# A two-layer hybrid decoder on eight cores: convolution taps by a table of positions, group 0's x added into the feed-forward's buffer, w_in reloaded block by block

## The diff under test

The units of a group move a little from "K" to "C1". In groups 0 to 2 a table gives the number of taps that have to be done at each position; missing ones are run there. Group 0's x + projection is written to `XF` instead of `XM`, and its norm reads it there; its store to `xm` and piece 0's load are left out, and group 2's x is loaded as soon as group 0's additions are done. The second layer's `Win` blocks 2 to 6 are each loaded behind the last use in group 8, instead of together after the last of them.

```diff
-WEIGHT = [2, 2, 2, 2, 2, 2, 2, 2, 2, 2, 2, 2, 5, 3, 3, 2]
+WEIGHT = [2, 2, 2, 2, 2, 2, 2, 2, 2, 2, 2, 2, 4, 4, 3, 2]
+def loads(t, k):
+    return slotuse(t, k) - (1 if t < 2 else 0)
+def stored(m):
+    return m // 2 + m % 2
+        def xmix(m, tt):
+            return XF[:, tt, :] if m == 0 else XM[m % 2][:, tt, :]
...
 # SyncE, load_x(m)
-                if m >= 2:
-                    sp.wait_ge(S.xms[s], 16 * (m // 2))
+                if m == 2:
+                    sp.wait_ge(S.d_wo, 2 * TI(1))
+                if m > 2:
+                    sp.wait_ge(S.xms[s], 16 * stored(m - 2))
                     sp.wait_ge(S.d_xn, NC(qn2(m - 2) + 1))
...
-                store_x(m)
-                if ending(m) == 0:
-                    load_xf(0)
+                if m > 0:
+                    store_x(m)
...
 # VectorE, wo(m): the residual addition of the output projection
+                if m == 0:
+                    dve.wait_ge(S.p_sel, 4)
...
-                        x = XM[m % 2][:, tt, half * 512:(half + 1) * 512]
-                        dve.tensor_tensor(out=x, in0=ps[bank_wo(m, 2 * tt + half)][:], in1=x, op=ALU.add).then_inc(S.d_wo, 1)
+                        h = slice(half * 512, (half + 1) * 512)
+                        dve.tensor_tensor(out=xmix(m, tt)[:, h], in0=ps[bank_wo(m, 2 * tt + half)][:], in1=XM[m % 2][:, tt, h], op=ALU.add
+                                          ).then_inc(S.d_wo, 1)
...
+            TAPS = dict(C1=4, C2=8, D=12, A3=16, A4=20, N2=24, A5=28, A6=33, A7=38, A8=43, A9=46, N1=48, A1=53, A2=58)
+            def even(m, pos):
+                if m is not None and m < 3:
+                    some_taps(m, max(0, TAPS[pos] + 62 * m - taps[0]))
...
                 units(units_at(m, "A3"), m, 3)
+                even(m, "A3")
                 norm_x(m - 1, qn2(m - 1), 1)
                 cx(m)
                 units(units_at(m, "A4"), m, 9)
+                even(m, "A4")
...
 # GpSimd
+            def next_win(m, sem_done, j):
+                if m == 8:
+                    pool.wait_ge(sem_done[0], sem_done[1])
+                    load_win(1, (j,))
             for m in range(NM):
-                for pos in ("A3", "A4", "N2", "A5", "A6"):
-                    units(units_at(m, pos))
+                units(units_at(m, "A3"))
+                next_win(m, (S.p_c, 9), 2)
+                units(units_at(m, "A4"))
+                next_win(m, (S.p_x, 9), 3)
+                units(units_at(m, "N2"))
+                units(units_at(m, "A5"))
+                next_win(m, (S.p_v, 17), 4)
+                units(units_at(m, "A6"))
                 vpow(m)
                 units(units_at(m, "A7"))
                 units(units_at(m, "A8"))
+                next_win(m, (S.p_u, 18), 5)
...
                 units(units_at(m, "A9"))
-                if m == 8:
-                    pool.wait_ge(S.p_b, m + 1)
-                    load_win(1, (2, 3, 4, 5, 6))
+                next_win(m, (S.p_b, 9), 6)
```

More of the change, by code:

```diff
@@ L570, in load_xf @@
             def load_xf(k):
-                if k == 0:
+                if k == 1:
                     sp.wait_ge(S.spill, 16 * 3)
-                for m in range(max(last_group(k) - 1, 0), last_group(k) + 1):
-                    sp.wait_ge(S.xms[m % 2], 16 * (m // 2 + 1))
+                for m in range(max(last_group(k) - 1, 1), last_group(k) + 1):
+                    sp.wait_ge(S.xms[m % 2], 16 * stored(m))
                 for t in range(NTF[k]):
@@ L1079, in norm_sq @@
                         act.wait_ge(S.d_wo, 2 * TI(m) + 2 * tt + 2)
-                    ins = act.activation(out=xn[:, tt, :], in_=XM[m % 2][:, tt, :], func=AF.Square, scale=1.0 / 32.0,
+                    ins = act.activation(out=xn[:, tt, :], in_=xmix(m, tt) if q == qn2(m) else XM[m % 2][:, tt, :], func=AF.Square, scale=1.0 / 32.0,
                                          accum_out=nst[:, q % 2, 0, tt:tt + 1])
@@ L1345, in norm_x @@
                 for tt in range(nt(m)):
-                    dve.scalar_tensor_tensor(out=xn[:, tt, :], in0=XM[m % 2][:, tt, :], scalar=nst[:, q % 2, 2, tt:tt + 1], in1=gb[i][:],
+                    dve.scalar_tensor_tensor(out=xn[:, tt, :], in0=xmix(m, tt) if i == 1 else XM[m % 2][:, tt, :], scalar=nst[:, q % 2, 2, tt:tt + 1], in1=gb[i][:],
                                              op0=ALU.mult, op1=ALU.mult).then_inc(S.d_xn, 1)
@@ L1529, in f2 @@
                 if b == 0 and half == 0:
-                    dve.wait_ge(S.xfl[t], 16 * slotuse(t, k))
+                    if k == 0:
+                        dve.wait_ge(S.d_wo, 2 * TI(1))
+                    else:
+                        dve.wait_ge(S.xfl[t], 16 * loads(t, k))
                 if b > 0:
@@ L1601, in vector_engine @@
                 units(units_at(m, "A4"), m, 9)
+                even(m, "A4")
                 convc(m, 0)
                 units(units_at(m, "N2"), m, 9)
+                even(m, "N2")
                 vstat(m, 0)
                 units(units_at(m, "A5"), m)
+                even(m, "A5")
                 if nt(m) == 2:
@@ L1608, in vector_engine @@
                 units(units_at(m, "A6"), m)
+                even(m, "A6")
                 convc(m, 1)
                 units(units_at(m, "A7"), m)
+                even(m, "A7")
                 vnorm(m)
@@ L1613, in vector_engine @@
                 units(units_at(m, "A8"), m)
+                even(m, "A8")
                 yc(m)
                 units(units_at(m, "A9"), m)
+                even(m, "A9")
                 if m + 1 < NM:
@@ L1620, in vector_engine @@
                 units(units_at(m, "N1"), m, 0)
+                even(m, "N1")
                 ya(m, 1)
@@ L1623, in vector_engine @@
                     units(units_at(m, pos), m)
+                    even(m, pos)
                 units(units_at(m, "K"), m)
@@ L1637, in vector_engine @@
                 units(at_c1, nx)
+                even(nx, "C1")
                 units(units_at(m, "C2"), nx, 9)
+                even(nx, "C2")
                 wo(m)
                 units(units_at(m, "D"), nx, 9)
+                even(nx, "D")
             units(units_at(NM, "A3"), None)
```

## The program it belongs to

```python
for l in range(2):
    h = rmsnorm(x, norm1_g[l])                     # D_MODEL 1024
    z = h @ w_in[l]                                # 2304 columns, split in seven
    u, v = gelu(za_u), layernorm(gelu(za_v))
    ya = u * (tril(W_s) v + bias)                  # in chunks of 128 positions, 8 heads
    glu = zb_a * sigmoid(zb_g)
    yb = silu(layernorm(causal_dwconv(glu, 31 taps) + b_conv_b))   # 256 channels
    yc = zc_b * causal_dwconv(zc_c * zc_x, 3 taps)
    x = x + concat(ya, yb, yc) @ w_out[l]
    h = rmsnorm(x, norm2_g[l])
    x = x + square(relu(h @ w_ff1[l])) @ w_ff2[l]  # 1024 -> 4096 -> 1024
y = rmsnorm(x, norm_f_g)
```

## The kernel as it stood

| | before |
|---|---|
| three runs, us | 1557.91, 1696.0, 1781.34 (median 1696.0) |
| profiled execution, us | 1559.55 |
| its span on the slowest core (core 5), us | 1557.9 |
| spans of the eight cores, us | 1540.9 to 1557.9 |
| PE busy | 1448.2 us, 93% |
| DVE / ACT / POOL busy | 63% / 41% / 18% |
| mean DMA rate | 145 GB/s |
| software queue (weights) | 131.09 MB, 59.1% of the 16 engines |
| chain of waits, by engine | PE 76%, DMA 9%, issue 5%, DVE 5%, ACT 2% |

### Profiler output for the unedited kernel

How to read it: one execution, slowest core, us unless ns; L and a number is a source line. 1 busy time by engine, 2 the same in 40 slices (tenths; PEclk the granted TensorE clock), 3 DMA queues, 4 the chain that set the end, 5 groups by cost and what they waited for, 6 DMA issues and landing times.

```text
span 1557.9 us, 29685 instructions; the slowest of 8 cores (1540.9 to 1557.9 us)
## 1 busy us (share of the span) xinstructions
PE 1448.2 (93%) x9434; PEld 883.2 (57%) x9434; DVE 980.3 (63%) x2124; ACT 632.4 (41%) x1316; POOL 287.6 (18%) x432
## 2 busy tenths in 40 slices
PE   5678878999999999898999999999998999989997
PEld 4445646567665655555656565656555555545553
DVE  3885768688774755665777675767666673643213
ACT  2224424445343524524435334425335234344343
POOL 5201211122111121310211111111112111112111
PEclk9788989999999999999999999999999999999999
DMA  9998979856797677999666598555567666569982
GB/s 169 182 193 116 184 121 220 157 89 143 129 211 143 123 111 166 167 215 223 139 93 128 84 222 173 126 82 123 76 155 195 118 111 93 102 129 231 143 128 76
DMA packets 168905, 225.43 MB, mean 145 GB/s; under 512 B 7118, under 2 KB 141490, under 8 KB 168754
## 3 DMA queue, kind: packets, MB, share of 16 engines
q0 software_dynamic: 135232, 131.09, 59.1%
q1 hardware_dynamic: 33522, 92.44, 17.8%
HBM read 310.72 MB, written 43.84 MB: 228 GB/s over the span
## 4 chain that ended last, share of the span: by engine, by line
PE 76%; DMA 9%; issue 5%; DVE 5%; ACT 2%; POOL 1%; DVEq 0%; SPq 0%; ACTq 0%; POOLq 0%
PE ps L985 26%; PE ps L1000 26%; PE ps L711 10%; PE ps L914 8%; DMA W<-w_ff 4%; PE ps L765 3%; DMA Win<-w_in 2%; PE ps L820 1%; DMA XM<-xin 1%; DVE acc L1333 1%; DVE xn L1346 1%; DMA hd<-uv 1%; DMA xm<-XM 1%; PE ps L898 0%; DVE XF L1534 0%
## 5 line engine op out<-in xcount | busy, mean ns | idle before, releaser
L985 PE MATMUL ps<-h2T,W 128*128 128x384 bf16 (+1 forms) x3328 | 512.8, 310 | 20.9 <-ACT rlt L1218 12.1
L1000 PE MATMUL ps<-W,aT 128*128 128x512 bf16 x2176 | 493.0, 381 | 3.4 <-DVE XF L1534 2.2
L985 PEld LDWEIGHTS ps<-h2T,W 128*128 128x128 bf16 x3328 | 325.8, 99 | 178.2 <-issue 32.3
L1333 DVE SCALAR_TENSOR_TENSOR acc<-G,cA,acc 128x256 f32<-128x256 f32 x960 | 401.9, 479 | 0.8 <-issue 0.3
L1534 DVE TENSOR_TENSOR XF<-ps,XF 128x512 f32<-128x512 f32 x272 | 187.8, 690 | 285.6 <-PE ps L1000 285.0
L1000 PEld LDWEIGHTS ps<-W,aT 128*128 128x128 bf16 x2176 | 211.6, 98 | 243.2 <-issue 10.3
L1218 ACT ACTIVATE rlt<-ps 128x384 bf16<-128x384 f32 (+1 forms) x416 | 186.9, 450 | 373.9 <-PE ps L985 372.4
L1674 POOL DMA_DIRECT2D W<-w_ff x224 | 172.2, 772 | 783.5 <-PE ps L1000 421.6
L711 PE MATMUL ps<-hT,Win 128*128 128x256 bf16 (+1 forms) x2016 | 236.7, 273 | 5.8 <-ACT hT L1093 3.1
L711 PEld LDWEIGHTS ps<-hT,Win 128*128 128x128 bf16 x2016 | 192.3, 100 | 47.7 <-issue 9.9
L1233 ACT ACTIVATE aT<-rlt 128x384 bf16<-128x384 bf16 (+1 forms) x416 | 194.8, 475 | 0.0
(11 more groups left out here) (121 smaller groups left out, 717.0 us busy)
## 6 DMA issues: line engine op xcount, KB each, us to landing
W<-w_ff POOLq DMA_DIRECT2D x224, 512.0 KB, 8.7
XF<-xm SPq DMA_DIRECT2D x34, 512.0 KB, 11.3
xm<-XM SPq DMA_DIRECT2D x16, 1024.0 KB, 4.7
xf<-XF SPq DMA_DIRECT2D x17, 512.0 KB, 8.6
y<-XF SPq DMA_DIRECT2D x17, 512.0 KB, 5.0
XM<-xin SPq DMA_DIRECT2D x8, 1024.0 KB, 10.1
XM<-xf SPq DMA_DIRECT2D x8, 1024.0 KB, 7.6
hd<-uv SPq DMA_DIRECT2D x11, 512.0 KB, 8.3
```

Of the source, the lines that this page charges most:

```text
L985: ins = pe.matmul(ps[u % 2][:, 0:n], lhsT=W[uh][:, c, hc % 4 * 128:(hc % 4 + 1) * 128], rhs=h2T[:, t0:t0 + n_t, c, :], start=(c == 0), sto ...
L1000: ins = pe.matmul(ps[2 + u % 2][:], lhsT=aT[:, c, t * 128:(t + 1) * 128], rhs=W[2 + half][:, c, :], start=(c == 0), stop=(c == 7))
L1333: ins = dve.scalar_tensor_tensor(out=dst, in0=src, scalar=bcw(l, k, c), in1=dst, op0=ALU.mult, op1=ALU.add)
```

## Expected

TensorE was taken as close to full except in the first 330 us and around the turn to the second layer, where it waits. Savings of 4.8 + 2 + 6 + 2 + 2 = 17 us from 1558 gave 1541 us, range 1524 to 1562.

## Timing with the edit

Run time went down by 0.9%.

| | before | after |
|---|---|---|
| median of all runs, us | 1631.56 (6 runs) | 1546.2 (6 runs) |
| lowest run, us | 1557.91 | 1543.4 |
| ratio after / before, 95% interval | | 0.991 (0.9894 to 0.9927) |
| profiled execution, us | 1559.55 | 1551.22 |
| its span on the slowest core, us | 1557.9 (core 5) | 1549.6 (core 3) |

The medians hold runs in which one die went slower; the ratio leaves those out. It says 0.9% faster, 14 us of 1558 (0.009 x 1558), with an interval of 11 to 17 us.

What follows compares the result with a forecast made beforehand.

Steps and rivals of the forecast that it cites:

- Taps moved ahead of the transposes that wait for them: Groups 1 and 2: taps run in VectorE's gaps before the transposes of acc, which wait 8.2 us in one group; 6 us.
- Group 0's store of x leaves the chain: Group 2's x loads some 12 us earlier, so TensorE's largest wait for the feed-forward squares goes; 4.8 us.
- 1 MB of store and 1 MB of load less: Group 0's store and the load of XF go, while a feed-forward weight load costs TensorE 3.1 us; 2 us.
- More feed-forward units behind C1 cover the wait for tcp in the first groups: Weights K 4, C1 4 put units later to cover TensorE's wait for tcp, 8.4 us in four groups; 2 us.
- w_in in blocks: Second layer: w_in blocks start earlier, less heaped before a feed-forward load that costs TensorE 4.8 us; 2 us.
- The wait for xn stays: First 330 us: transposes' wait for xn, 14.0 us in 15 pieces, is unchanged, as VectorE has the same multiplies.
- The way to a slower kernel: Taps delay norm multiplies and feed-forward additions, xn wait doubles (+14 us), only the store's 4.8 us is saved; about 1567 us.

## Review

### Why the direction and the sum held, and three of the five terms did not

The kernel became 0.9% faster, 14 us of 1558 (interval 11 to 17 us), and the profile's slowest span went from 1557.9 to 1549.6 us. The main cause is the table of taps: put alone into the kernel before, it gave a ratio of 0.9959 (0.9928 to 0.999), 6.4 us, and shortened the stretch from group 1's to group 2's output projection from 69.7 to 64.0 us in the median of the cores, as in the full change. The second is the blockwise load of the second layer's w_in: alone 0.9978 (0.9968 to 0.9989), 3.4 us. The prediction had said 17 us from five terms, 1541 us. That its sum came near is luck: two terms that it gave 8 us measured 9.8 us together, and three that it gave 8.8 us measured nothing that can be told from none.

- *Taps moved ahead of the transposes that wait for them, 6 us.* Right: 6.4 us. Eighteen taps (7.20 us) in one heap became 2, and TensorE's wait fell from 8.2 to 1.9 us, of which some 2 us returned as waits for the norm's output.
- *Group 0's store of x leaves the chain, so group 2's x comes 12 us earlier and TensorE's wait of 4.8 us for the squares is gone.* This is the step that failed. The load was indeed issued 13.8 us earlier and the wait was gone on six of the eight cores, but the edit alone measured 1.001 (0.9989 to 1.0031). The prediction took the wait that ended last as the price of the load, and did not look at what VectorE did meanwhile: it waited only 2.4 us for that norm. ScalarE started on x 10 us earlier, VectorE's multiply behind it only 3.4 us earlier, as VectorE's queue (taps of group 1 and small norm work) was the next limit. With group 1's taps cut to 8 columns the kernel took 1561.35 us and with the store removed as well 1551.14 us: the same edit was then worth 10 us.
- *1 MB of store and 1 MB of load less, 2 us.* Not seen: they are part of the same edit, whose whole was nil. The wait for weights that it was priced by, 3.1 us, stood on one core of the kernel before (at most 0.2 us on the others); with the 2 MB gone one core still waited 4.0 us.
- *More feed-forward units behind C1 cover the wait for tcp in the first groups, 2 us.* Missed. That wait stayed (8.4 to 9.4 us by core before, 8.6 to 9.8 us after). The two weights alone measured 0.9994 (0.9974 to 1.0014), which leaves room for 4 us at most; what they shortened was the stretch from group 9's to group 10's output projection, from 78.0 to 76.5 us, a place the prediction did not name.
- *w_in in blocks, 2 us.* Right in its mechanism and too small: 3.4 us. The prediction read the wait for W on the slowest core, 4.8 us; on other cores it was up to 8.9 us, followed by a granted clock of 0.78, where 16 matmuls took 5.28 us for 2.77. With the blocks the longest wait of any core was 3.8 us, and 4.1 us in the full change.
- *The wait for xn stays.* Not quite: it was 14.0 us on the slowest core before and after, but that core ran at a lower granted clock after (0.80 from 140 to 220 us). The median of the eight cores grew from 14.0 to 15.6 us.
- *The way to a slower kernel, taps pushing norms and additions back by 14 us,* did not come about. With the table alone such a shift was 2.3 us in group 2's stretch. The prediction's own time for this case, 1567 us, lay outside its range, which ended at 1562 us.

The four parts alone add to 9 us (6.4 + 3.4 + 0.9 - 1.6) where the whole gave 14. Their intervals, up to 5 us each way, allow for the difference. If it is real, the profiles point to the turn of the layers rather than to the early x: from group 0's to group 2's output projection took 127.4 us in the median with the table alone and 128.0 us with the full change (135.1 us before), while the turn took 230.2 us on its slowest core before, 228.0 us with the blocks alone, 227.4 us with the weights alone and 224.0 us with both. This is one profile of each; neither pair, taps with x in XF or blocks with weights, was timed by itself, so it stays open.

### What to carry to other kernels

A wait that ended last was worth no more here than the slack of the next engine behind it: before a load on the chain is priced, look whether the engine that consumes its result was idle or merely busy with other work in that time. Here a 9.5 us wait of ScalarE stood against 2.4 us of VectorE's. Work that can run anywhere, like these taps, is worth spreading so that none is left in a heap where another engine waits. And for a kernel on eight cores, read a DMA wait and the granted clock on all of them: the slowest core here had a wait of 4.8 us for weights before and none after, while other cores had 8.9 and 4.1 us.

### What the runs showed of the hardware

- With a DMA share of 1.07 to 1.11 by core from 620 to 720 us in the kernel before, TensorE's longest wait for feed-forward weights at the turn was between nothing and 9.8 us by core in it and the other kernels that load w_in in one heap; starting the blocks of w_in earlier cut the longest to some 4 us, although both queues moved the same 131.09 and 92.44 MB.
- A wait of 8.93 us for DMA was followed by 2.5 us more: 16 matmuls of 128x384 took 5.28 us for 2.77, at a granted clock of 0.78 in those 10 us. On other cores of the same profile the 16 took 4.04 us behind a wait of 4.83 us and 2.76 us behind one of 1.02 us.
- In one execution of the kernel after, two cores had a granted clock of 0.80 and 0.83 from 140 to 220 us where the other six had 0.96 to 1.00, and took 69.6 and 71.5 us for a stretch that took the others 63.4 to 64.1 us.
- A tap on 8 columns is not 32 times shorter than one on 256, so most of the short one's time is not its columns. Nine of them took 1.54 us (0.17 us each) with the taps cut short, against 3.65 us (0.41 us each) before:

```profile
99.84 3.65 DVE L1333 SCALAR_TENSOR_TENSOR acc<-G,cA,acc 128x256 f32<-128x256 f32 x9
98.25 1.54 DVE L1335 SCALAR_TENSOR_TENSOR acc<-G,cA,acc 128x8 f32<-128x8 f32 x9
```
